# The first layer's down blocks: cast from DRAM to DRAM ahead of time, or cast on the way in and written back

## The chip, the cores and the metric

The kernel runs on all 8 cores of one Trainium2 chip. Each core takes two of the sixteen sequences and computes both layers for them; the cores exchange nothing, and each holds a copy of all weights in its own DRAM tensors. The metric is the device time of the slowest core in microseconds (us). Engines are named as in the profile: PE (matmul), PEld (weight load), DVE (vector), ACT (scalar), POOL (GpSimd) and SP. Here POOL and SP mostly issue DMAs. Only POOL's DMAs change the type of what they carry.

## The reference, cut to what matters

```python
def swiglu(h, w_gate, w_up, w_down):
    return (jax.nn.silu(h @ w_gate) * (h @ w_up)) @ w_down
...
    for layer in range(DEPTH):
        h = rmsnorm(x, mix_norm[layer])
        if layer % 2 == 0:
            p = h @ w_in_even[j]
            q, f_pre, i, g, u, v = jnp.split(p, even_splits, axis=-1)
            a_out = hgrn2(q, f_pre, i, g, lower_bounds[j], hgrn_gnorm[j])
            b_out = spatial_gating(jax.nn.gelu(u), jax.nn.gelu(v), ...)
            x = x + jnp.concatenate([a_out, b_out], axis=-1) @ w_out_even[j]
        else:
            ...
        h = rmsnorm(x, ffn_norm[layer])
        x = x + swiglu(h, ffn_gate[layer], ffn_up[layer], ffn_down[layer])
    return rmsnorm(x, final_norm)
```

D_MODEL is 1024, SEQ 2048, the hidden width of the SwiGLU 2816. All weights arrive in float32; the kernel multiplies in bfloat16.

## The kernel before

**Tiles and slots.** Activations lie with features on the partitions and 512 positions in a row. A core has 16 tiles: 8 of layer 0 (tile 0 to 7), then 8 of layer 1. The program is one list of steps that `slot_steps(s)` writes out for slots 0 to 17, and every engine walks the same list. Slot s holds the mixer of tile s and, woven into it, the feed-forward part of tile s-1. So slot 0 holds the mixer of tile 0 alone, and slot 1 the mixer of tile 1 with tile 0's output projection and feed-forward.

**Steps.** In a layer-0 mixer, `Pf`, `Pi`, `Pg`, `Pq`, `Pv` and `Pu` are the six parts of the input projection (k from 0 to 3 each), `kt`, `sp` and `po` the recurrence, and `z` the spatial gate. `y` (0 to 7) is the output projection; tile 0's runs at the start of slot 1, `y` 0 to 3 ahead of `Pf` of tile 1 and `y` 4 to 7 behind it. `F` (22 steps) is one 128-wide channel of gate and up, 16 matmuls of 512 columns; all F steps stand before the down projection `D`, which is 4 pairs of output chunks with 3 blocks each, 176 matmuls in all.

**Weights.** They come in blocks of 128 x 2048. Feed-forward blocks (`fblocks`: per tile 22 gate and up blocks, numbers 0 to 21, then 12 down blocks, numbers 22 to 33, of which each third has 1536 columns) go through a ring of five buffers, `wF`. Mixer blocks (`mblocks`, 16 in tile 0) go through another ring of five, `wM`. When the last matmul on a block is done, `refill` loads the block that stands five later into its buffer.

**The first tile.** DRAM holds the weights in float32 (`wffn`, `wmix`). For tile 0, POOL loads every block with a cast to bfloat16 into its ring buffer (L1764), and SP copies the buffer, once it has landed, to a bfloat16 tensor in DRAM (`keep`, L1886, into `wffnb` or `wmixb`). Tile 1 and all later tiles of layer 0 load from there, on SP's queue and without a cast. A buffer of tile 0 may be overwritten only when it has been used and also its copy to DRAM has landed: `wait_used` waits for `wF_kept` or `wM_kept`. So tile 0's ring turns in four legs, load, use, copy back, next load.

**Issue order.** POOL and SP issue in the order of the list, and a wait holds up all that stands behind it on that engine. POOL also loads the inputs (`sb_xn`, L1790, and `sb_xr`, L1799), stores the intermediate (`mid`, L1807), and casts layer 1's weights from DRAM to DRAM in slots 2 to 7, one block at each odd F step (`cast_next`, L1834). In slot 1 POOL has, one behind the other: the block for `y` 4 and 5, the first five feed-forward blocks (L1764), four loads of `sb_xn` for tile 2, and the block for `y` 6 and 7.

Of the kernel before, what the change touches and what calls it, by code (L numbers as in the profile page):

```python
# [22 lines left out]
NCH = DFF // 128  # L23
NC = D // 128
DOWN_K = (8, 8, 6)
NG = len(DOWN_K)
# [431 lines left out]
NBF = NCH + 4 * NG  # L458
# [28 lines left out]
def ffn_block(b):  # L487

    if b < NCH:
        ch = b // 2 * 2  # L490
        return WBLK, ("F", ch), ("F", ch + 1)
    q, kg = divmod(b - NCH, NG)
    return DOWN_K[kg] * 256, ("D", q, kg, 0), ("D", q, kg, 1)
# [25 lines left out]
def build_program():  # L519
# [13 lines left out]
    wffn_d = din("wffn", [2, NBF, 128, WBLK])  # L533
# [7 lines left out]
    with es:  # L541
# [3 lines left out]
        def semaphore(name):  # L545
            return es.enter_context(nc.semaphore(name))
# [16 lines left out]
        ring = pairs = 0  # L563
# [124 lines left out]
        wF_kept = [semaphore("wF%d_kept" % i) for i in range(NWF)]  # L688
        wM_kept = [semaphore("wM%d_kept" % i) for i in range(NWM)]
        w1_cast = semaphore("layer1_weights_cast")  # L690
        xn_in = [semaphore("xn%d_loaded" % i) for i in range(4)]
        xr_in = [semaphore("xr%d_loaded" % i) for i in range(4)]
        stored = [semaphore("xr%d_stored" % i) for i in range(4)]
# [73 lines left out]
        def loaded(order, units):  # L767

            counts = {}
            out = {}  # L770
            for i, (tile, b) in enumerate(order):
                sem = units[0 if tile == 0 else 1][i % len(units[0])]
                counts[sem] = counts.get(sem, 0) + 16
                out[tile, b] = (i % len(units[0]), (sem, counts[sem]))
            return out
# [939 lines left out]
        def wait_used(eng, ring, i):  # L1715

            if ring == "F":
                p, b = fblocks[i]
                _, _, final = ffn_block(b)
                if final[0] == "F":  # L1720
                    eng.wait_ge(*U[p, "gu"[b % 2], final[1]].full)
                else:
                    _, q, kg, _ = final
                    if kg == NG - 1:
                        eng.wait_ge(*U[p, "d", q, 1].full)
                    else:
                        eng.wait_ge(*down_done.at(p, q * (NG - 1) + kg))
                if p == 0:
                    eng.wait_ge(wF_kept[i % NWF], 16 * (i // NWF + 1))
            else:  # L1730
                s, b = mblocks[i]
                _, _, (what, k) = mixer_blocks(s)[b]
                if what == "cv" and b - 10 < NCVB - 1:
                    eng.wait_ge(*conv_used.at(s - NT, b - 10))
                else:
                    eng.wait_ge(*U[s, {"ga": ("gt", "a")[b % 2], "ur": "qb", "uq": "qn"}.get(what, what), k].full)
                if s == 0:
                    unit, count = kept_no[b]
                    eng.wait_ge(wM_kept[unit], 16 * count)

        def cast_on_load(ring, i):
            return (fblocks if ring == "F" else mblocks)[i][0] == 0

        def load(eng, ring, i):

            tile, b = (fblocks if ring == "F" else mblocks)[i]
            layer = tile // NT
            n = (ffn_block(b) if ring == "F" else mixer_blocks(tile)[b])[0]
            dst, (sem, _) = (fw if ring == "F" else mw)(tile, b)
            if tile == 0:  # L1750
                src = wffn_d[0, b] if ring == "F" else wmix_d[0][b]
            elif ring == "F":
                src = wffnb_d[layer, b]
                if layer == 0 and tile == 1:
                    first = fno[0, b]
                    eng.wait_ge(wF_kept[first % NWF], 16 * (first // NWF + 1))
            else:
                src = wmixb_d[layer][b]
                if layer == 0 and tile == 1:
                    unit, count = kept_no[b]  # L1760
                    eng.wait_ge(wM_kept[unit], 16 * count)
            if tile == NT:
                eng.wait_ge(w1_cast, 16 * (NBF + NBM[1]))
            eng.dma_start(out=dst[:, 0:n], in_=src[:, 0:n]).then_inc(sem, 16)  # L1764

        def refill(eng, ring, i, casting):
            n = NWF if ring == "F" else NWM
            if i + n < len(fblocks if ring == "F" else mblocks) and cast_on_load(ring, i + n) == casting:
                wait_used(eng, ring, i)
                load(eng, ring, i + n)  # L1770


        def pool_program(pool):
# [47 lines left out]
            def place_conv_result(s):  # L1821
# [3 lines left out]
                for a in range(4):  # L1825
                    for f in range(NPH):
                        pool.dma_start(out=czT[32 * a:32 * a + 32, :, f, :],
                                     in_=cvz[32 * f:32 * f + 32, a::4, :]).then_inc(conv_out, 16)

            def cast_next(p, ch):  # L1830
                if to_cast and 1 <= p < NT - 1 and ch % 2:
                    dst, src, n = to_cast.pop()
                    pool.wait_ge(*U[p, "u", ch].full)
                    pool.dma_start(out=dst[:, 0:n], in_=src[:, 0:n]).then_inc(w1_cast, 16)  # L1834
# [9 lines left out]
            for st in steps[4:]:  # L1844
# [16 lines left out]
                    pool.tensor_tensor(out=rstd16, in0=sumsq, in1=mhalf16, op=ALU.pow).then_inc(vrs.sem, 1)  # L1861
                for ring, i in block_steps(st)[1]:
                    refill(pool, ring, i, True)
                if what == "F":
                    cast_next(*st[1:])
                if st == ("Pu", 0, 3):
# [191 lines left out]
```

## Time and profile before

| | us |
|---|---|
| median of 3 runs | 3230.53 |
| lowest and highest run | 3226.17, 3746.5 |
| profiled execution, span on the slowest core (core 3) | 3219.6 |
| spans of the 8 cores in it | 3204.6 to 3219.6 |
| PE busy | 3055.6 (95%) |
| DVE busy | 1660.8 (52%) |
| ACT busy | 1332.5 (41%) |
| POOL busy | 326.4 (10%) |
| DMA moved | 612.55 MB, mean 190 GB/s |

The profile has a time for the profiled execution only as the span from its first to its last instruction, 3219.6 us; the lowest run and the median stand 6.6 and 10.9 us above it. The third run lies far from both and is left out of account. PE is busy nearly all the time. The page's row of 40 slices of 80 us shows where it is not: the first four slices, slots 0 and 1, stand at 4, 6, 9 and 8 tenths.

### The profile page before, as it was taken

The numbers are of one execution on the slowest core, as the hardware profiler recorded it, in microseconds if no ns is written. First come the engines' busy times: TensorE is split into PE (matmuls) and PEld (weight loads), VectorE is DVE, ScalarE is ACT, GpSimd is POOL, SyncE is SP. The second block draws the span as 40 slices with busy tenths as digits, with TensorE's granted clock in tenths as the row PEclk, the third lists the DMA queues.
The fourth block names the chain that finished last, engine by engine and source line by source line (L and its number), as shares of the span: only waits on it lengthen the run. The fifth ranks groups of instructions, "written<-read, shape, count | busy, mean of one in ns | idle before, by whom it ended". The sixth has DMA issues, their size and how long they took to land.

```text
span 3219.6 us, 49850 instructions; the slowest of 8 cores (3204.6 to 3219.6 us)
## 1 busy us (share of the span) xinstructions
PE 3055.6 (95%) x15833; PEld 1401.2 (44%) x15833; DVE 1660.8 (52%) x2576; ACT 1332.5 (41%) x1945; POOL 326.4 (10%) x573
## 2 busy tenths in 40 slices
PE   4698899999999999999999999999999999999998
PEld 1243344444444444444445444453444544445343
DVE  3753464546446464545454554646646456463543
ACT  4452352625345352534333444435434344443521
POOL 1111000000001001001111011110111101111000
PEclk9799999999999999999999999999999999999999
DMA  9789988687777778447566384662756637456234
GB/s 219 177 199 220 258 181 237 178 205 214 196 218 183 242 183 240 153 150 239 183 221 200 113 268 139 198 214 81 242 180 209 216 114 261 140 188 216 70 113 156
DMA packets 171497, 612.55 MB, mean 190 GB/s; under 512 B 22976, under 2 KB 23232, under 8 KB 170432
## 3 DMA queue, kind: packets, MB, share of 16 engines
q1 hardware_dynamic: 126000, 443.13, 42.9%
q0 software_dynamic: 45248, 166.23, 22.4%
q8 instruction: 140, 2.29, 0.3%
q14 instruction: 109, 0.89, 0.1%
HBM read 592.49 MB, written 88.34 MB: 211 GB/s over the span
## 4 chain that ended last, share of the span: by engine, by line
PE 67%; DVE 11%; DMA 7%; issue 7%; ACT 6%; DVEq 1%; ACTq 0%; POOL 0%; SPq 0%; POOLq 0%
PE ps L799 67%; DVE sb_arena L1353 4%; ACT sb_arena L1125 2%; ACT L1125 2%; DMA sb_wF<-wffn 2%; DMA sb_wM<-wmix 1%; DVE sb_ssum L1353 1%; DMA sb_xr<-mid 1%; DMA wffnb<-sb_wF 1%; DVE sb_hTF L1361 1%; ACT sb_sq L1125 1%; DVE sb_arena L1361 1%; DMA sb_wM<-wmixb 1%; DVE sb_mixT L1353 1%; DMA sb_xr<-x 1%
## 5 line engine op out<-in xcount | busy, mean ns | idle before, releaser
L799 PE MATMUL ps<-sb_hTF,sb_wF 128*128 128x512 bf16 x5632 | 1246.8, 379 | 26.8 <-ACT sb_gb L1125 10.3
L799 PEld LDWEIGHTS ps<-sb_hTF,sb_wF 128*128 128x128 bf16 x5632 | 542.3, 98 | 687.7 <-issue 54.8
L799 PE MATMUL ps<-sb_act,sb_wF 128*128 128x512 bf16 x2816 | 640.2, 382 | 17.0 <-DMA sb_wF<-wffn 13.5
L1353 DVE TENSOR_TENSOR sb_act<-sb_gb,ps 128x512 bf16<-128x512 bf16 x352 | 241.0, 686 | 577.9 <-PE ps L799 388.2
L1125 ACT ACTIVATE sb_arena<-ps 128x512 bf16<-128x512 f32 (+4 forms) x584 | 389.6, 707 | 343.6 <-PE ps L799 313.1
L799 PE MATMUL ps<-sb_hTm,sb_wM 128*128 128x512 bf16 x1920 | 433.1, 383 | 23.0 <-DMA sb_wM<-wmix 11.1
L1353 DVE TENSOR_TENSOR sb_arena<-sb_arena 128x512 f32<-128x512 f32 (+12 forms) x430 | 359.3, 852 | 138.4 <-ACT sb_arena L1125 107.3
L799 PEld LDWEIGHTS ps<-sb_act,sb_wF 128*128 128x128 bf16 x2816 | 267.2, 98 | 351.0 <-issue 50.9
L1125 ACT ACTIVATE sb_gb<-ps 128x512 bf16<-128x512 f32 x352 | 206.7, 595 | 462.9 <-PE ps L799 455.5
L1125 ACT ACT_TABLE_LOAD x166 | 213.0, 1283 | 442.4 <-PE ps L799 422.3
L1353 DVE TENSOR_TENSOR sb_xr<-ps,sb_xr 128x512 f32<-128x512 f32 x240 | 163.3, 688 | 348.6 <-PE ps L799 332.1
L799 PEld LDWEIGHTS ps<-sb_hTm,sb_wM 128*128 128x128 bf16 x1920 | 187.8, 98 | 257.4 <-issue 40.7
L799 PE MATMUL ps<-sb_arena 128*128 128x512 bf16 (+7 forms) x1728 | 244.6, 288 | 15.8 <-DVE sb_arena L1353 8.5
L799 PE MATMUL ps<-sb_mixT,sb_wM 128*128 128x512 bf16 x1024 | 232.7, 387 | 16.9 <-DVE sb_mixT L1353 10.9
L1353 DVE TENSOR_TENSOR sb_ssum<-sb_ssum,sb_sq 128x512 f32<-128x512 f32 x240 | 165.0, 687 | 52.9 <-ACT sb_sq L1125 45.8
L1125 ACT ACTIVATE sb_arena<-sb_arena 128x512 f32<-128x512 f32 (+4 forms) x208 | 142.8, 717 | 107.8 <-DVE sb_arena L1353 97.2
L799 PEld LDWEIGHTS ps<-sb_arena 128*128 128x128 bf16 (+1 forms) x1728 | 114.4, 96 | 157.1 <-issue 88.7
L1125 ACT ACTIVATE sb_sq<-sb_xr 128x512 f32<-128x512 f32 x176 | 107.3, 626 | 179.0 <-DVE sb_ssum L1353 110.8
L799 PEld LDWEIGHTS ps<-sb_mixT,sb_wM 128*128 128x128 bf16 x1024 | 101.3, 99 | 144.4 <-issue 29.4
L1353 DVE TENSOR_TENSOR sb_arena<-ps,sb_arena 128x512 bf16<-128x512 f32 (+2 forms) x112 | 86.9, 798 | 127.3 <-PE ps L799 82.1
L799 PE MATMUL ps<-sb_arena,sb_wM 128*128 128x128 bf16 (+1 forms) x1408 | 131.9, 248 | 6.3 <-DVE sb_arena L1353 3.3
L1125 ACT ACTIVATE sb_sq<-sb_xn 128x512 f32<-128x512 f32 x144 | 84.9, 621 | 118.6 <-DVE sb_ssum L1353 73.7
(86 smaller groups left out, 1698.4 us busy)
## 6 DMA issues: line engine op xcount, KB each, us to landing
sb_wF<-wffnb SPq DMA_DIRECT2D x450, 512.0 KB, 4.5
sb_wM<-wmixb SPq DMA_DIRECT2D x280, 512.0 KB, 5.6
sb_wF<-wffnb SPq DMA_DIRECT2D x60, 384.0 KB, 3.7
sb_xn<-mid POOLq DMA_DIRECT2D x36, 512.0 KB, 15.0
sb_xn<-x POOLq DMA_DIRECT2D x32, 512.0 KB, 15.9
sb_xr<-x POOLq DMA_DIRECT2D x32, 512.0 KB, 11.8
mid<-sb_xr POOLq DMA_DIRECT2D x32, 512.0 KB, 5.7
sb_wF<-wffn POOLq DMA_DIRECT2D x30, 512.0 KB, 12.6
```

What stands on the lines that cost most here:

```text
L799: return pe.matmul(out, lhsT=lhsT, rhs=rhs, start=st, stop=sp, skip_group_check=True)
L1125: return act.activation(out=out, in_=in_, func=func, **kw)
L1353: return dve.tensor_tensor(out=out, in0=in0, in1=in1, op=op)
L1361: return dve.scalar_tensor_tensor(out=out, in0=in0, scalar=scalar, in1=in1, op0=op0, op1=op1)
```

## The change

The 12 down blocks of layer 0 no longer take tile 0's way. POOL casts them from `wffn` to `wffnb` with 12 DMAs that touch no buffer of the core, three behind each of four steps of slot 0: `Pq` 3, `Pg` 3, `Pv` 1 and `Pv` 3 (`cast_down`). Tile 0 loads its down blocks like every later tile, from `wffnb` on SP's queue; the wait for `down_cast` asks that all 12 casts have landed. SP copies no down block back, and the five refills that overwrite down blocks of tile 0 wait for no copy. The 22 gate and up blocks stay as they were.

```diff
--- before.py
+++ after.py
@@ -688,6 +688,7 @@
         wF_kept = [semaphore("wF%d_kept" % i) for i in range(NWF)]
         wM_kept = [semaphore("wM%d_kept" % i) for i in range(NWM)]
         w1_cast = semaphore("layer1_weights_cast")
+        down_cast = semaphore("layer0_down_cast")
         xn_in = [semaphore("xn%d_loaded" % i) for i in range(4)]
         xr_in = [semaphore("xr%d_loaded" % i) for i in range(4)]
         stored = [semaphore("xr%d_stored" % i) for i in range(4)]
@@ -769,7 +770,7 @@
             counts = {}
             out = {}
             for i, (tile, b) in enumerate(order):
-                sem = units[0 if tile == 0 else 1][i % len(units[0])]
+                sem = units[0 if tile == 0 and (order is mblocks or b < NCH) else 1][i % len(units[0])]
                 counts[sem] = counts.get(sem, 0) + 16
                 out[tile, b] = (i % len(units[0]), (sem, counts[sem]))
             return out
@@ -1725,7 +1726,7 @@
                         eng.wait_ge(*U[p, "d", q, 1].full)
                     else:
                         eng.wait_ge(*down_done.at(p, q * (NG - 1) + kg))
-                if p == 0:
+                if cast_on_load("F", i):
                     eng.wait_ge(wF_kept[i % NWF], 16 * (i // NWF + 1))
             else:
                 s, b = mblocks[i]
@@ -1739,7 +1740,8 @@
                     eng.wait_ge(wM_kept[unit], 16 * count)
 
         def cast_on_load(ring, i):
-            return (fblocks if ring == "F" else mblocks)[i][0] == 0
+            tile, b = (fblocks if ring == "F" else mblocks)[i]
+            return tile == 0 and (ring == "M" or b < NCH)
 
         def load(eng, ring, i):
 
@@ -1747,11 +1749,13 @@
             layer = tile // NT
             n = (ffn_block(b) if ring == "F" else mixer_blocks(tile)[b])[0]
             dst, (sem, _) = (fw if ring == "F" else mw)(tile, b)
-            if tile == 0:
+            if cast_on_load(ring, i):
                 src = wffn_d[0, b] if ring == "F" else wmix_d[0][b]
             elif ring == "F":
                 src = wffnb_d[layer, b]
-                if layer == 0 and tile == 1:
+                if tile == 0:
+                    eng.wait_ge(down_cast, 16 * (NBF - NCH))
+                elif tile == 1 and b < NCH:
                     first = fno[0, b]
                     eng.wait_ge(wF_kept[first % NWF], 16 * (first // NWF + 1))
             else:
@@ -1826,6 +1830,11 @@
                     for f in range(NPH):
                         pool.dma_start(out=czT[32 * a:32 * a + 32, :, f, :],
                                      in_=cvz[32 * f:32 * f + 32, a::4, :]).then_inc(conv_out, 16)
+
+            def cast_down(q):
+                for b in range(NCH + q * NG, NCH + q * NG + NG):
+                    n = ffn_block(b)[0]
+                    pool.dma_start(out=wffnb_d[0, b, :, 0:n], in_=wffn_d[0, b, :, 0:n]).then_inc(down_cast, 16)
 
             def cast_next(p, ch):
                 if to_cast and 1 <= p < NT - 1 and ch % 2:
@@ -1861,6 +1870,9 @@
                     pool.tensor_tensor(out=rstd16, in0=sumsq, in1=mhalf16, op=ALU.pow).then_inc(vrs.sem, 1)
                 for ring, i in block_steps(st)[1]:
                     refill(pool, ring, i, True)
+                for q, at in enumerate((("Pq", 0, 3), ("Pg", 0, 3), ("Pv", 0, 1), ("Pv", 0, 3))):
+                    if st == at:
+                        cast_down(q)
                 if what == "F":
                     cast_next(*st[1:])
                 if st == ("Pu", 0, 3):
```

On POOL, in the middle of slot 0. `sb_wM` are mixer blocks, here those for `Pu` and for `y` 0 to 3, and `sb_wF` the first feed-forward blocks. Before:

```order
L1764 DMA sb_wM0<-wmix0 128x2048 [waits bank5_full,wM0_kept]
L1764 DMA sb_wM1<-wmix0 128x2048 [waits bank7_full,wM1_kept]
L1764 DMA sb_wM2<-wmix0 128x2048 [waits bank5_full,wM2_kept]
L1764 DMA sb_wM3<-wmix0 128x2048 [waits bank7_full,wM3_kept]
L1859 TENSOR_SCALAR sb_arena<-sb_arena 128x16 [waits setup_dve,v_var]
L1861 TENSOR_TENSOR sb_arena<-sb_arena 128x16 [waits pool_step]
L1764 DMA sb_wM1<-wmix0 128x2048 [waits bank7_full,wM1_kept]
L1764 DMA sb_wF0<-wffn 128x2048
```

Now:

```order
L1768 DMA sb_wM0<-wmix0 128x2048 [waits bank5_full,wM0_kept]
L1768 DMA sb_wM1<-wmix0 128x2048 [waits bank7_full,wM1_kept]
L1837 DMA wffnb<-wffn 16x16384 x2
L1837 DMA wffnb<-wffn 128x1536
L1768 DMA sb_wM2<-wmix0 128x2048 [waits bank5_full,wM2_kept]
L1837 DMA wffnb<-wffn 16x16384 x2
L1837 DMA wffnb<-wffn 128x1536
L1837 DMA wffnb<-wffn 16x16384 x2
L1837 DMA wffnb<-wffn 128x1536
L1768 DMA sb_wM3<-wmix0 128x2048 [waits bank7_full,wM3_kept]
L1837 DMA wffnb<-wffn 16x16384 x2
L1837 DMA wffnb<-wffn 128x1536
```

Three casts (`wffnb<-wffn`) now stand ahead of the block for `y` 0 and 1, nine ahead of that for `y` 2 and 3, and all twelve ahead of the block for `y` 4 and 5, the feed-forward blocks and everything else that POOL issues for slot 1. The nine have only one wait between them.

On SP, at the end of slot 1's F steps. Here `wffnb<-sb_wF` is a copy back; in the first list the copies are those of blocks 16 to 21, then of the first six down blocks. Before:

```order
L1886 DMA wffnb<-sb_wF1 128x2048 [waits wF1_cast]
L1886 DMA wffnb<-sb_wF2 128x2048 [waits wF2_cast]
L1886 DMA wffnb<-sb_wF3 128x2048 [waits wF3_cast]
L1886 DMA wffnb<-sb_wF4 128x2048 [waits wF4_cast]
L1886 DMA wffnb<-sb_wF0 128x2048 [waits wF0_cast]
L1886 DMA wffnb<-sb_wF1 128x2048 [waits wF1_cast]
L1886 DMA wffnb<-sb_wF2 128x2048 [waits wF2_cast]
L1886 DMA wffnb<-sb_wF3 128x2048 [waits wF3_cast]
L1886 DMA wffnb<-sb_wF4 128x1536 [waits wF4_cast]
L1886 DMA wffnb<-sb_wF0 128x2048 [waits wF0_cast]
L1886 DMA wffnb<-sb_wF1 128x2048 [waits wF1_cast]
L1886 DMA wffnb<-sb_wF2 128x1536 [waits wF2_cast]
```

Now, again from the copy of block 16 on:

```order
L1898 DMA wffnb<-sb_wF1 128x2048 [waits wF1_cast]
L1898 DMA wffnb<-sb_wF2 128x2048 [waits wF2_cast]
L1768 DMA sb_wF2<-wffnb 128x2048 [waits bank3_full,wF2_kept,layer0_down_cast]
L1898 DMA wffnb<-sb_wF3 128x2048 [waits wF3_cast]
L1898 DMA wffnb<-sb_wF4 128x2048 [waits wF4_cast]
L1768 DMA sb_wF3<-wffnb 128x2048 [waits bank2_full,wF3_kept,layer0_down_cast]
L1768 DMA sb_wF4<-wffnb 128x1536 [waits bank3_full,wF4_kept,layer0_down_cast]
L1898 DMA wffnb<-sb_wF0 128x2048 [waits wF0_cast]
L1898 DMA wffnb<-sb_wF1 128x2048 [waits wF1_cast]
L1768 DMA sb_wF0<-wffnb 128x2048 [waits bank2_full,wF0_kept,layer0_down_cast]
L1768 DMA sb_wF1<-wffnb 128x2048 [waits bank3_full,wF1_kept,layer0_down_cast]
L1768 DMA sb_wF2<-wffnb 128x1536 [waits down_block_used,layer0_down_cast]
```

The loads of the down blocks have moved from POOL to SP, where each waits for its buffer ahead of the next copies back: the first one, for the last F step that uses block 17 and for that block's copy, stands ahead of the copies of blocks 18 and 19.

## Rows read from the trace of the kernel before

**Rows 1.** Span and mean granted TensorE clock, by core.

```profile
core 0: 3204.8 us, clock 0.988
...
core 3: 3219.6 us, clock 0.986
```

**Rows 2.** Timeline of PE, core 3, end of slot 1: start, duration, count, [idle before <-releaser].

```profile
282.90 5.34 PE L799 MATMUL ps<-sb_hTF,sb_wF 128*128 128x512 bf16 x24 [1.48 <-DMA sb_wF<-wffn]
288.08 3.62 PE L799 MATMUL ps<-sb_act,sb_wF 128*128 128x512 bf16 x16
...
329.71 7.89 PE L799 MATMUL ps<-sb_act,sb_wF 128*128 128x512 bf16 x28 [4.31 <-DMA sb_wF<-wffn]
...
343.40 2.75 PE L799 MATMUL ps<-sb_act,sb_wF 128*128 128x512 bf16 x12 [1.68 <-DMA sb_wF<-wffn]
345.99 4.26 PE L799 MATMUL ps<-sb_hTm,sb_wM 128*128 128x512 bf16 x19
```

**Rows 3.** The same timeline at tile 2's down projection, slot 3.

```profile
677.54 38.15 PE L799 MATMUL ps<-sb_act,sb_wF 128*128 128x512 bf16 x176
715.53 7.07 PE L799 MATMUL ps<-sb_hTm,sb_wM 128*128 128x512 bf16 x32
```

**Rows 4.** Chain of waits, core 3, 245 to 350 us: start, duration, what.

```profile
281.48 11.56 DMA sb_wF<-wffn
...
293.11 10.95 DMA wffnb<-sb_wF
...
328.85 14.42 DMA sb_wF<-wffn
```

**Rows 5.** Timeline of POOL's DMA issues, core 3, slots 0 and 1.

```profile
75.81 0.53 POOL L1764 DMA_DIRECT2D sb_wM<-wmix  x1 [3.26 <-DMA wmixb<-sb_wM]
79.72 0.53 POOL L1764 DMA_DIRECT2D sb_wM<-wmix  x1 [3.38 <-DMA wmixb<-sb_wM]
101.69 0.53 POOL L1764 DMA_DIRECT2D sb_wM<-wmix  x1 [21.45 <-PE ps L799]
...
116.96 2.65 POOL L1764 DMA_DIRECT2D sb_wF<-wffn  x5
135.24 2.11 POOL L1790 DMA_DIRECT2D sb_xn<-x  x4 [15.62 <-DVE sb_hTm L1361]
137.32 0.56 POOL L1764 DMA_DIRECT2D sb_wM<-wmix  x1
...
276.77 0.53 POOL L1764 DMA_DIRECT2D sb_wF<-wffn  x1 [4.57 <-DMA wffnb<-sb_wF]
...
328.85 0.53 POOL L1764 DMA_DIRECT2D sb_wF<-wffn  x1 [2.58 <-DMA wffnb<-sb_wF]
```

**Rows 6.** Timeline of PE, core 3, tile 0's output projection at the start of slot 1.

```profile
129.73 9.98 PE L799 MATMUL ps<-sb_mixT,sb_wM 128*128 128x512 bf16 x32 [8.58 <-DVE sb_mixT L1353]
...
154.50 6.10 PE L799 MATMUL ps<-sb_mixT,sb_wM 128*128 128x512 bf16 x16 [4.43 <-DMA sb_wM<-wmix]
```

**Rows 7.** By stretch: length, PE, PEld, DVE, ACT, POOL busy, PE clock, DMA share, GB/s.

```profile
88.00:104.00 16.00, 12.28 (x99) 5.85 (x97) 12.97 (x20) 8.89 (x14) 0.53 (x1) 0.79 0.05 5
104.00:120.00 16.00, 9.82 (x50) 4.36 (x50) 7.55 (x25) 12.24 (x22) 6.92 (x8) 0.96 0.76 237
120.00:154.50 34.50, 20.93 (x84) 8.80 (x85) 24.19 (x36) 11.24 (x16) 2.64 (x5) 0.75 1.01 219
252.00:346.00 94.00, 75.07 (x316) 30.89 (x316) 28.21 (x43) 12.43 (x19) 10.57 (x20) 0.95 1.01 215
360.00:380.00 20.00, 18.67 (x87) 8.33 (x86) 14.28 (x25) 8.73 (x14) 0.00 (x0) 1.00 1.01 337
```

**Rows 8.** DMA queues, 640.4 to 649.4 us: packets, MB written, share of the stretch.

```profile
q0 software_dynamic: 32, 0.52, 31.9%
```

**Rows 9.** The same for 469.8 to 475 us, one cast beside plain loads.

```profile
q0 software_dynamic: 18, 0.52, 93.1%
q1 hardware_dynamic: 301, 1.08, 71.2%
```

## The prediction

> **What bounds the kernel now.** The spans by core come first: they lie between 3204.8 and 3219.6 us, and the slowest, core 3, is the one read here [rows 1]. PE bounds the run as a whole, so only stretches in which PE waits can give anything. The chain of waits names one that the change touches, the last 90 us of slot 1. From 281 us on it is not made of matmuls at all but of one buffer of the `wF` ring going round: a cast load of 11.56 us, its copy back of 10.95 us, and so on to a last load of 14.42 us that lands as PE starts its last block [rows 4]. One turn is about 23 us and the ring has five buffers, so tile 0 gets a block each 4.6 us, where PE wants one each 3.45 us (16 matmuls at 0.216 us, from 38.0 us for 176 [rows 3]). The DMA engines are full, share 1.01 from 252 to 346 us [rows 7].
>
> PE's timeline gives the loss. Tile 0's down projection begins at 288.08 and the next work at 345.99, 57.9 us; pauses like 4.31 and 1.68 us ended by `sb_wF<-wffn` stand in it [rows 2]. Tile 2's, with nothing to wait for, takes 677.54 to 715.53, 38.0 us [rows 3]. The difference, 19.9 us, is all that faster down blocks can give in that part.
>
> The stretch into which the casts go is the other half. Slot 0 is no idle place for DMA: the share is 1.01 from 120 to 154.5 us, and only 0.05 from 88 to 104 and 0.76 from 104 to 120 [rows 7]. At its end PE waits as well: `y` 6 and 7 begin at 154.50 after a wait of 4.43 us for `sb_wM<-wmix` [rows 6]. POOL issued that block at 137.32, behind five cast loads from 116.96 and four loads of `sb_xn` from 135.24, and it landed 17 us later [rows 5, 6].
>
> **Part 1, the down phase.** The 12 cast loads from 276.77 to 328.85 [rows 5] and their 12 copies go; 12 plain loads on SP's queue come. A buffer now turns in three legs without the copy, and the traffic of the phase falls to plain loads, the copies of the last gate and up blocks, and the stores of the intermediate. Plain blocks are what tile 2 lives on with no wait [rows 3]. The head of the phase is the doubtful part, because SP's loads wait ahead of copies. The load of block 22 waits for the copy of block 17, which in the trace let POOL go at 276.77 [rows 5]. Only behind it do the copies of 18 and 19 go out, some 5 to 8 us later than now; with no cast behind block 21 in the queue they should land by 284, blocks 23 and 24 be issued then and land by 288, and the copies of 20 and 21, issued at 284 too, free the next two buffers at 288. PE needs block 22 at 288.1, 23 at 291.5, 24 at 295 and 25 at 297.6. I take no wait there: 57.9 becomes 38.0, a gain of **19.9 us**. The other end is that each of blocks 23 to 25 comes some 2 to 3 us late, a gain of 12.
>
> **Part 2, the end of F.** PE waits 1.48 us for block 21 at 282.90 [rows 2]. The delayed copies leave its cast load more of the engines: **1.5 us** gained, between 0 and 1.5.
>
> **Part 3, the casts in slot 0.** POOL's own issue time is nothing (half a microsecond each, as for its loads [rows 5], on an engine that waits 21.45 us ahead of 101.69). The wait for `down_cast` costs nothing either: it is asked at some 277 us, more than 100 us after the casts. What costs is DMA time ahead of the last `y` block. 12 casts are 11 full ones by size (8, and 4 of three quarters). One such cast took 31.9% of 9.0 us, 2.9 us of all 16 engines, in a loose stretch [rows 8], and 93.1% of 5.2 us, 4.8 us, beside plain loads that themselves showed 71.2% [rows 9]. The two sum to far more than 100%, so they overlap and the 4.8 is too much for what a cast takes from others. I take 3.0, near the loose one, since POOL's queue is otherwise mostly alone there: 33 us. The free time between 88 and 120 is 0.95 x 16 + 0.24 x 16 = 19 us [rows 7], and the casts, issued from 76 us on, are queued through all of it. What remains, 33 - 19 = 14 us, pushes back whatever stands behind, since from 120 us on nothing is free. The blocks for `Pu` are queued ahead of the casts, and those for `y` 0 to 3, issued at 79.72 and 101.69 [rows 5], have until 129.73 [rows 6]; with 20 us of casts and more ahead they land by some 100 and 122. The last `y` block lands at 168.5 instead of 154.5. PE waits for it with nothing else to do (the steps are in order), so **14 us** are lost. All of slot 1 shifts with it, and no free DMA time after 154 wins it back, for each later load is released by PE's own progress.
>
> **Part 4, the clock.** After the wait of 4.43 us the 16 matmuls of `y` 6 and 7 take 6.10 us where 3.45 is usual [rows 6], so part of them ran at the lower of the two clocks, 1.2 against 2.4 GHz; the mean granted clock from 120 to 154.5 us is 0.75 [rows 7]. A wait of 18 us can hold it there a little longer: **1 us** lost, between 0 and 3.
>
> **Sum.** -19.9 - 1.5 + 14 + 1 = -6.4 us on a span of 3219.6, 3213.2. The median stands 10.9 us above that span; I keep it: 3224.1. This is 0.2%, inside the 2% that a measurement of this kernel can tell from no change.
>
> **A rule beside the trace.** The stretch from 360 to 380 us, all plain traffic at a full share, moved 337 GB/s [rows 7]. A cast from DRAM to DRAM reads 1.05 MB and writes 0.52 MB, 1.57 MB on DRAM's side; at 337 GB/s it would be 4.7 us. Against that speaks the stretch from 469.8 to 475 us, in which a whole cast and 1.08 MB of plain loads [rows 9], 2.65 MB on DRAM's side, went through in 5.2 us, 510 GB/s. The Trainium skill, page "DMA: Bandwidth & Descriptors", section "Bandwidth", says that with both cores of an HBM domain streaming each gets about half, some 358 GB/s; by an estimate from it a cast is 4.4 us, the part 48 us, the loss 29 us and the net 9 us slower. By that rule the trace agrees in the first stretch and disagrees in the second.
>
> **The rivals.**
> - *The casts cost little.* If a cast mostly fits beside other transfers, as [rows 9] suggest, it takes under 2 us of the engines, 11 x 1.8 = 20 us, and the free 19 us swallow them. The delay is 1 us: -21.4 + 1 = -20, a time of 3210. For it speaks the sum of 164% there; against it that nine casts in a row have only each other and few plain transfers to overlap with.
> - *Slower: the last `y` block becomes the worse wait.* All eight cores cast at the same moment and DRAM sets the pace, 4.8 us each as the upper row has it [rows 9]: 53 - 19 = 34 us of delay at 154.50, +34 + 1 - 21.4 = +14, a time of 3244. It turns from gain to loss at a cast of (21.4 - 1 + 19) / 11 = 3.6 us.
> - *SP's queue starves the head of the down phase.* The copies of blocks 18 to 21 stand behind waits. If they land 4 us later each than I reckoned, the gain is 12, and -12 + 14 + 1 = +3: 3234. The order of SP's rows speaks for it, the emptied DMA engines against it.
> - *The change does nothing*, because the waits for down blocks are for something else: the chain [rows 4] excludes it nearly.
>
> **How the numbers follow.** Forecast 0.42, casts cheap 0.25, the slower rival 0.20, SP's queue 0.13. The predicted time is the forecast's, 3224. The range runs from below the cheap casts to the dear ones: low 3204, as the cheap case may reach 3210 with 6 us of spread between runs, high 3246. No case comes near 64 us, the 2%, in either direction: faster by over 2% 0.01, within 2% 0.97, slower by over 2% 0.02.
>
> **What the profile of the changed kernel would show.** Part 1: the down projection of tile 0 in 38 to 40 us, no pause ended by `sb_wF` above 1 us; a pause at blocks 23 to 25 would show SP's queue. Part 3: a DMA share near 1 from 88 us to beyond 150, `y` 6 and 7 starting near 168 after a wait near 18 us; a wait under 8 or over 30 us would show that the price of a cast is wrong. Part 4: those 16 matmuls in 6 to 8 us. The prediction fails if the first projections of slot 0 or `y` 0 to 5 come to wait as well, or if the slots behind do not simply shift.

## The result and the profile after

The change made the kernel slightly slower. The median of the 6 runs after is 3289.29 us (3246.06 to 3468.89) against 3228.35 us before (6 runs, 3225.09 to 3746.5). In some executions, three of the six after, one or both dies run at a lower clock: medians and ranges below are of all runs, ratios of the undisturbed ones alone (here 3246.06, 3248.52 and 3254.76 us), and of the run with small packets, whose trace is of a disturbed execution, core 3 is given beside core 4, because it kept its clock (0.99 from 200 to 280 us, core 4 0.81). The ratio is 1.0063, 95% interval 1.0047 to 1.0079, some 20 us. That is within 2%, yet clear of the noise and in the other direction than the forecast, which was a gain of 6 us; all three runs lie above 3246, the top of its range.

The spans by core of the profiled execution after (3254.76 us), which answer to [rows 1]. Core 4 is the slowest and is the one read below; core 3 is the one of the rows of before, and where a number is set against those rows, core 3 or the same core before is given too.

```profile
core 3: 3225.5 us, clock 0.985
core 4: 3253.2 us, clock 0.981
```

PE's timeline at tile 0's output projection, core 4, which answers to [rows 6]:

```profile
130.12 6.24 PE L800 MATMUL ps<-sb_mixT,sb_wM 128*128 128x512 bf16 x16 [8.58 <-DVE sb_mixT L1354]
139.75 6.54 PE L800 MATMUL ps<-sb_mixT,sb_wM 128*128 128x512 bf16 x16 [3.39 <-DMA sb_wM<-wmix]
...
161.00 6.16 PE L800 MATMUL ps<-sb_mixT,sb_wM 128*128 128x512 bf16 x16 [6.79 <-DMA sb_wM<-wmix]
194.70 6.37 PE L800 MATMUL ps<-sb_mixT,sb_wM 128*128 128x512 bf16 x16 [27.54 <-DMA sb_wM<-wmix]
```

The same core before:

```profile
150.47 5.16 PE L799 MATMUL ps<-sb_mixT,sb_wM 128*128 128x512 bf16 x16 [2.71 <-DMA sb_wM<-wmix]
```

Three of the four `y` blocks are now waited for, and the last starts at 194.70, 44 us later than before on this core, after a wait of 27.54 us where 2.71 stood. On core 3 it starts at 193.75, 39 us later than in [rows 6]. The same timeline at the end of slot 1, which answers to [rows 2], on core 4 and then on core 3:

```profile
326.31 38.69 PE L800 MATMUL ps<-sb_act,sb_wF 128*128 128x512 bf16 x176
364.84 2.54 PE L800 MATMUL ps<-sb_hTm,sb_wM 128*128 128x512 bf16 x11
```

```profile
317.98 5.34 PE L800 MATMUL ps<-sb_hTF,sb_wF 128*128 128x512 bf16 x24 [1.37 <-DMA sb_wF<-wffn]
323.16 38.15 PE L800 MATMUL ps<-sb_act,sb_wF 128*128 128x512 bf16 x176
361.14 7.07 PE L800 MATMUL ps<-sb_hTm,sb_wM 128*128 128x512 bf16 x32
```

All 176 matmuls of the down projection stand in one row without a pause: 38.5 us on core 4, and on core 3 38.0 us from 323.16 to 361.14, where [rows 2] took 57.9. So both halves of the change show, each in its place, and the bad one is the larger.

POOL's issues, core 4, which answer to [rows 5]:

```profile
77.85 1.50 POOL L1837 DMA_DIRECT2D wffnb<-wffn  x3
81.24 0.56 POOL L1768 DMA_DIRECT2D sb_wM<-wmix  x1 [1.89 <-DMA wmixb<-sb_wM]
81.79 3.02 POOL L1837 DMA_DIRECT2D wffnb<-wffn  x6
102.23 0.57 POOL L1768 DMA_DIRECT2D sb_wM<-wmix  x1 [17.43 <-PE ps L800]
102.80 1.49 POOL L1837 DMA_DIRECT2D wffnb<-wffn  x3
...
154.20 0.62 POOL L1768 DMA_DIRECT2D sb_wM<-wmix  x1 [45.02 <-DMA wmixb<-sb_wM]
154.82 2.85 POOL L1768 DMA_DIRECT2D sb_wF<-wffn  x5
157.62 2.15 POOL L1794 DMA_DIRECT2D sb_xn<-x  x4
159.70 0.61 POOL L1768 DMA_DIRECT2D sb_wM<-wmix  x1
```

Nine casts go out within 7 us and three more at 102.80. The block for `y` 4 and 5, issued ahead of 116.96 before [rows 5], goes out at 154.20, after 45.02 us of waiting for a copy back. The chain of waits shows why it is so long (start, duration, what):

```profile
102.22 30.56 DMA wmixb<-sb_wM
...
132.90 0.32 SPq L1768
...
133.31 20.35 DMA wmixb<-sb_wM
...
159.70 34.87 DMA sb_wM<-wmix
```

Two copies back stand one behind the other on SP, with the load of tile 1's next block into the first buffer between them (the `SPq` row). With the DMA engines full of casts they take 30.56 and 20.35 us, where in the kernel before SP's copies to `wmixb` and loads from it took 3.2 to 9.4 us on this core between 90 and 170 us, and then the last `y` block takes 34.87 us to land. The stretches, core 4, which answer to [rows 7] (same columns):

```profile
88.00:104.00 16.00, 12.35 (x95) 5.79 (x94) 13.15 (x21) 8.79 (x14) 1.77 (x4) 0.80 1.04 128
104.00:120.00 16.00, 10.35 (x61) 4.68 (x57) 7.55 (x26) 11.85 (x21) 3.91 (x3) 0.95 0.98 128
120.00:154.50 34.50, 20.44 (x68) 7.68 (x68) 19.20 (x31) 6.49 (x11) 0.30 (x1) 0.68 0.90 161
154.50:195.00 40.50, 6.46 (x17) 2.23 (x18) 10.39 (x16) 6.40 (x9) 5.80 (x11) 0.60 0.93 208
```

The share stood at 0.05 from 88 to 104 us before; now it is 0.9 or more up to 195 us. The GB/s here count what is written; from 88 to 120 us it is 128, so the engines are full but deliver little.

To see where the time stays, the start of the same matmul can be compared in two traces, core by core. The mean over the 8 cores of (after minus before) is +41.2 us at `y` 6 and 7 (35 to 46), +19.8 behind tile 0's down projection (14 to 28) and +28.9 at the end (6 to 46). I call this the shift below and give it for each run in the same order. The difference of the first two, -21.4, is what the down phase and all that lies between `y` 6 and 7 and it gave; at the first matmul of the down projection the shift is +40.0, so some 20 of the 21.4 us come from the down phase. The last 9 us come and go in slots that the change does not touch, with a spread of 40 us between cores, and I read nothing into them.

### The profile page after: what moved, and what is told of

Same layout as the page of the kernel before. It is cut to its first block, busy times and chain, and to the rows that moved or that the text cites. A ratio compares the mean times of both kernels' runs of the same rounds, so it can differ in the third digit from the quotient of the medians.

```text
span 3253.2 us, 49826 instructions; the slowest of 8 cores (3225.5 to 3253.2 us)
## 1 busy us (share of the span) xinstructions
PE 3058.7 (94%) x15833; PEld 1402.2 (43%) x15833; DVE 1661.2 (51%) x2576; ACT 1332.4 (41%) x1945; POOL 326.6 (10%) x573
## 4 chain that ended last, share of the span: by engine, by line
PE 66%; DMA 10%; DVE 10%; issue 7%; ACT 6%; DVEq 1%; POOL 0%; ACTq 0%; SPq 0%; POOLq 0%
PE ps L800 65%; DVE sb_arena L1354 4%; ACT sb_arena L1126 2%; ACT L1126 2%; DMA sb_xr<-mid 2%; DMA sb_wM<-wmix 2%; DMA wmixb<-sb_wM 2%; DMA sb_wF<-wffnb 2%; DMA sb_wM<-wmixb 1%; DVE sb_ssum L1354 1%; DVE sb_hTF L1362 1%; ACT sb_sq L1126 1%; DMA wffnb<-sb_wF 1%; DVE sb_arena L1362 1%; DVE sb_mixT L1354 1%
## 5 line engine op out<-in xcount | busy, mean ns | idle before, releaser
L800 PE MATMUL ps<-sb_hTm,sb_wM 128*128 128x512 bf16 x1920 | 432.6, 382 | 22.8 <-DMA sb_wM<-wmix 10.1
L800 PE MATMUL ps<-sb_arena 128*128 128x512 bf16 (+7 forms) x1728 | 244.5, 288 | 15.5 <-DVE sb_arena L1354 8.5
## 6 DMA issues: line engine op xcount, KB each, us to landing
sb_xn<-mid POOLq DMA_DIRECT2D x36, 512.0 KB, 15.9
```

The lines of the kernel that those rows point to most:

```text
L800: return pe.matmul(out, lhsT=lhsT, rhs=rhs, start=st, stop=sp, skip_group_check=True)
```

## The experiments

Two theories stood at the start: that the casts' packets of 32 KB hold up everything else that shares the engines with them (theory A), or that the casts are simply that much work (theory B). Times are given as median and range, ratios against the kernel before.

**The same change with casts in packets of 4 KB.** A target whose rows are not contiguous makes each full cast 128 packets of 4 KB in place of 16 of 32 KB. The four casts of 1536 columns go out as 128 packets of 3 KB in either version.

```diff
+    wdown_d = nc.dram_tensor("wdown", [NBF - NCH, 128, WBLK + 128], BF16, kind="Internal").ap()
...
-                    pool.dma_start(out=wffnb_d[0, b, :, 0:n], in_=wffn_d[0, b, :, 0:n]).then_inc(down_cast, 16)
+                    pool.dma_start(out=wdown_d[b - NCH, :, 0:n], in_=wffn_d[0, b, :, 0:n]).then_inc(down_cast, 16)
```

> The same twelve casts at the same places, but into a DRAM tensor whose rows are padded by 128 elements, so that each cast goes out as 128 packets of 4 KB in place of 16 of 32 KB. Theory A (a plain transfer of 8 packets per DMA engine takes turns with packets of 32 KB, so copies back of 1.6 us of work took 30.56 and 20.35 us in the changed kernel, and POOL stood 45 us for the second): the copies back land within 12 us, POOL's 45 us wait falls below 25, y 6 and 7 start at 165 to 175 in place of 194.7, and the ratio to the kernel before is 0.996 to 1.000. Theory B (the casts simply bring about 5 us of DMA work each, whatever their packets, all cores casting at once): y 6 and 7 start at 185 to 195, the ratio stays at 1.005 to 1.008.

Measured: 3263.06 us (3254.0 to 3565.24), ratio 1.0081, interval 1.0056 to 1.0106. Shift at `y` 6 and 7 +42.1. POOL's and PE's timeline on core 4:

```profile
142.26 0.63 POOL L1769 DMA_DIRECT2D sb_wM<-wmix  x1 [31.63 <-DMA wmixb<-sb_wM]
...
147.69 0.54 POOL L1769 DMA_DIRECT2D sb_wM<-wmix  x1
```

```profile
195.99 4.43 PE L801 MATMUL ps<-sb_mixT,sb_wM 128*128 128x512 bf16 x10 [28.24 <-DMA sb_wM<-wmix]
```

The copies back did come through sooner and POOL was free 12 us earlier, yet the last `y` block landed no sooner (195.99 against 194.70): it was issued at 147.69 and took 48 us. Core 3 shows the same: POOL free at 135.88 instead of 152.35, the last block used at 195.18 instead of 193.75. Packet size moves who waits where; it does not move the end. POOL's queue, 88 to 100 us, core 4 (packets, MB written, share of the stretch):

```profile
q0 software_dynamic: 396, 1.31, 98.9%
```

POOL's queue is alone here and fills the engines, almost wholly with casts. For each byte written to DRAM as bfloat16 two were read as float32, so 1.31 MB are 3.93 MB on DRAM's side in 12 us, 328 GB/s, or 4.8 us for a cast of 1.57 MB. That is the price of the slower rival.

The Trainium skill, page "DMA: Bandwidth & Descriptors", section "Queues, rings and completion order", says that a DMA engine takes turns between queues packet by packet, which would let large packets crowd out a queue of small ones. By that rule the trace agrees for the copies back (30.56 and 20.35 us beside large packets, 21.02 and 17.66 beside small ones), and with twelve casts it is no part of the loss.

**The casts alone.** The kernel before, plus the 12 casts into a tensor that nobody reads.

```diff
+                    pool.dma_start(out=spare_d[b, :, 0:n], in_=wffn_d[0, b, :, 0:n]).then_inc(down_cast, 16)
```

> The kernel before with the twelve casts added, at the same places and in the same packets, into a tensor that nobody reads; tile 0's down blocks are loaded with a cast and copied back as before. It prices part 3 of the prediction alone. Both theories: y 6 and 7 at 190 to 196 in place of 154.5, that is 38 to 42 us later, and since nothing is given back the ratio is 1.010 to 1.014 (32 to 45 us). If part of the delay is swallowed later in slot 1, less.

Measured: 3285.12 us (3269.32 to 3744.97), ratio 1.0162, interval 1.006 to 1.0264. Shift +42.1, +44.2, +45.5. PE, core 4:

```profile
194.06 6.19 PE L801 MATMUL ps<-sb_mixT,sb_wM 128*128 128x512 bf16 x15 [30.13 <-DMA sb_wM<-wmix]
```

The casts by themselves bring the whole delay of the change, as expected, and nothing wins it back.

**The down loads alone.** No cast; the first layer's down blocks are loaded from `wmixb`, which holds mixer weights in bfloat16, so the first layer's down projections use other weights and the output is not the reference's.

```diff
-                src = wffnb_d[layer, b]
+                src = wmixb_d[0][b - NCH] if layer == 0 and b >= NCH else wffnb_d[layer, b]
```

> No casts at all: layer 0's down blocks are loaded by every tile as plain bfloat16 blocks from wmixb0, which SP has written in slot 0, so the first layer multiplies by other weights of the same shapes in its down projections, and the output is not the reference's. It prices parts 1 and 2 alone. Both theories: tile 0's down projection in 38 to 39 us, y 6 and 7 at 154 as before, 20 to 25 us less in all, ratio 0.992 to 0.994. A ratio at 1.000 would say that the gain of the down phase is lost again in later slots.

Measured: no ratio can be given; the lowest of 4 runs is 3211.3 us, the lowest of before beside it 3226.33. Shift +3.3, -16.6, -13.3: the step from the first to the second is -19.9 us. At the end 13 us are left where 20 to 25 were expected. With the previous run, +42.1 and -19.9 make +22, beside the +19.8 of the full change behind the down phase. The two halves add up within some 2 us.

**Six casts in place of twelve.** The last six down blocks only, three behind `Pq` 3 and three behind `Pg` 3; the first six keep the old way.

```diff
-                for q, at in enumerate((("Pq", 0, 3), ("Pg", 0, 3), ("Pv", 0, 1), ("Pv", 0, 3))):
+                for at, blocks in ((("Pq", 0, 3), range(28, 31)), (("Pg", 0, 3), range(31, 34))):
```

> Six casts in place of twelve, in packets of 32 KB: the last six down blocks, three casts behind Pq 3 and three behind Pg 3 of slot 0; the first six down blocks are loaded with a cast and copied back as before. Theory A (packets): the casts are over by about 112 us, just as SP's copies of 102 us go out, POOL's wait for the copy falls below 25 us, y 6 and 7 at 160 to 168, down phase half cured (about 46 us), ratio 0.997 to 1.000. Theory B (amount): six casts of 5 us less 19 us free leave about 9 us, y 6 and 7 at 164, and half of the gain, ratio 0.998 to 1.000. It tells the two apart less than the copies' landing times in it do: 20 us and more for A wherever they meet casts, under 15 for B.

Measured: 3245.96 us (3242.28 to 3765.45), ratio 1.0021, interval 0.9999 to 1.0043. Shift +19.1, +15.5, +19.5. Half the casts bring nearly half the delay. Ahead of the down projection the shift is +21.1, so the down phase with half its blocks still in the slow ring gains some 6 us. Both theories had missed: they put `y` 6 and 7 at 160 to 168 us and the ratio at 1.000 or below, and on core 4 it started at 173.0. Of SP's transfers to and from `wmixb` the slowest took 21.1 us and the median 10.7, so the sign that was to tell the two theories apart came out mixed.

**Twelve plain copies in place of the casts.** From here on the question was what a cast's work consists of: bytes read and written in DRAM, or the DMA engines' own handling. The kernel before, plus 12 DRAM-to-DRAM copies of 512 KB in float32, 0.52 MB read and 0.52 MB written, to spare. They write as much as a cast and read half.

```diff
+                    pool.dma_start(out=spare_d[b], in_=x_d[5 + t, :, 2 * c:2 * c + 2, :]).then_inc(down_cast, 16)
```

> The kernel before with twelve plain float32 copies of 512 KB from DRAM to DRAM (pieces of the input, into a tensor that nobody reads) where the casts-only kernel had its twelve casts: 0.52 MB read and 0.52 MB written each, against 1.05 and 0.52. Theory B1 (DRAM sets the pace when all cores stream: 4.8 us for a cast of 1.57 MB, 3.2 us for 1.05 MB): a copy costs 3.2 us, 12 of them 38, less the free 19, and y 6 and 7 start 19 to 23 us later than before, at 174 to 178; in the stretch from 88 to 100 us some 160 GB/s are written. Theory B2 (the DMA engines' own work on what is read or cast sets the pace): a plain copy costs 1.2 to 1.6 us as a plain load does, 12 of them hide in the free 19 us, y 6 and 7 start at 154 to 158, and 300 GB/s or more are written in that stretch.

Measured: 3249.41 us (3244.36 to 3670.74), ratio 1.0071, interval 1.0049 to 1.0094. Shift +24.7, +26.7, +28.3. POOL's queue, 90 to 100 us, core 3, and PE on that core:

```profile
q0 software_dynamic: 486, 1.77, 96.0%
```

```profile
178.99 3.42 PE L801 MATMUL ps<-sb_mixT,sb_wM 128*128 128x512 bf16 x8 [30.23 <-DMA sb_wM<-wmix]
```

1.77 MB written are 3.54 MB on DRAM's side in 10 us, 354 GB/s. (The cast load of the block for `y` 2 and 3 runs among the copies; it too has two bytes on DRAM's side for each one written.) That is near theory B1, which foresaw 160 GB/s written where B2 wanted 300. In [rows 7] plain traffic moved 337. Writing plainly, POOL's queue thus delivers 177 GB/s and casting 109, but counted on DRAM's side all three kinds run at 328 to 354.

Is it the casting that is dear? The trace of the kernel before has the same cast without a write to DRAM: from 120 to 140 us, core 3, POOL's queue alone carries cast loads from DRAM into buffers.

```profile
q0 software_dynamic: 846, 3.09, 101.9%
```

3.09 MB written as bfloat16 are 6.18 MB read in 20 us, 309 GB/s, or 3.4 us for a block. A cast from DRAM to DRAM has the same bytes to read and to convert; what it has more is the 0.52 MB written to DRAM, and it takes 4.8. So it is the bytes on DRAM's side that count, and not the casting.

**All twelve casts in slot 1.** Behind the last `y` block's load, three each after `Pi`, `Pg`, `Pq` and `Pv` 3 of tile 1.

```diff
-                for q, at in enumerate((("Pq", 0, 3), ("Pg", 0, 3), ("Pv", 0, 1), ("Pv", 0, 3))):
+                for q, at in enumerate((("Pi", 1, 3), ("Pg", 1, 3), ("Pq", 1, 3), ("Pv", 1, 3))):
```

> The changed kernel with all twelve casts moved behind the load of the last y block, three each behind Pi 3, Pg 3, Pq 3 and Pv 3 of slot 1, each time once PE has finished that step. Theory B (the amount of DMA work ahead of the down phase counts, wherever it stands): y 6 and 7 start at 154 as before, but the casts' 53 to 60 us, less some 13 us free between 160 and 188, come on top of the gate and up loads, so the down phase starts 35 to 45 us late and slot 1 ends 15 to 25 us later than before; ratio 1.004 to 1.008, as for the changed kernel. Theory C (the place was at fault: the casts hit the start of slot 1, where PE stands for one block): here they run beside work, slot 1 ends earlier than before, ratio 0.993 to 0.998.

Measured: 3244.51 us (3240.03 to 3739.42), ratio 1.0054, interval 1.0029 to 1.0078. Shift +0.1 at `y` 6 and 7, +40.2 ahead of the down projection, +20.1 behind it, +19.2 at the end. PE, core 3:

```profile
155.17 5.16 PE L800 MATMUL ps<-sb_mixT,sb_wM 128*128 128x512 bf16 x15 [5.89 <-DMA sb_wM<-wmix]
...
232.56 3.57 PE L800 MATMUL ps<-sb_hTF,sb_wF 128*128 128x512 bf16 x8 [30.57 <-DMA sb_wF<-wffn]
...
267.31 3.57 PE L800 MATMUL ps<-sb_hTF,sb_wF 128*128 128x512 bf16 x8 [12.81 <-DMA sb_wF<-wffn]
```

The `y` block is on time, and the same work comes back as two waits for gate and up blocks. The down phase starts 40 us late, within the 35 to 45 of theory B. The loss is one of amount, not of place; slot 1 has no more room than slot 0.

**Three casts.** The last three down blocks only, behind `Pg` 3 of slot 0: as much as the free time there should hold.

```diff
+                for at, blocks in ((("Pg", 0, 3), range(31, 34)),):
```

> Three casts only, behind Pg 3 of slot 0, for the last three down blocks; the other nine are loaded with a cast and copied back as before. By theory B 2.75 casts of 5.2 us are 14 us and fit into the 16 free us from 88 to 104: y 6 and 7 at 154 to 158. The gain is three blocks of the down phase, 2 to 5 us. Ratio 0.998 to 1.001.

Measured: 3219.07 us (3212.61 to 3745.51), ratio 0.9968, interval 0.9944 to 0.9992. Shift +0.4, -6.9, -9.3. PE, core 3:

```profile
151.26 5.30 PE L801 MATMUL ps<-sb_mixT,sb_wM 128*128 128x512 bf16 x16 [4.45 <-DMA sb_wM<-wmix]
```

The wait of [rows 6] is unchanged. Three casts are free, and the three blocks and their copies that leave the slow ring shorten the down phase by 7 us, more than the 2 to 5 expected. Of the versions that compute the reference this is the only one whose interval lies below the kernel before, by 0.3%.

**Three casts in slot 0 and three in slot 1.** Three more than fit, elsewhere.

```diff
+                for at, blocks in ((("Pg", 0, 3), range(28, 31)), (("Pi", 1, 3), range(31, 34))):
```

> Six casts, each three in a stretch with free DMA time: three behind Pg 3 of slot 0 (88 to 104 us), three behind Pi 3 of slot 1 (160 to 188 us, 13 us free). By theory B nearly all is hidden: y 6 and 7 at 154 to 158, gate and up blocks up to 3 us late, the down phase 6 to 10 us shorter. Ratio 0.996 to 0.999, a version that beats both. By theory A (packets of 32 KB hold up plain loads) SP's block loads for Pg to Pv of slot 1 come 10 us late, and the ratio is 1.000 to 1.003.

Measured: 3231.16 us (3220.95 to 3695.78), ratio 1.0014, interval 0.998 to 1.0047. Shift +2.6, +2.3, +5.5, and +9.8 ahead of the down projection (-3 to 22 by core). On the mean the three in slot 1 delay the F steps by 7 us and the down phase gives 7 back: they cost what they bring, and the version that was to beat both did not.

**Six and three casts in packets of 4 KB.** The six-cast run had delayed `y` 6 and 7 by some 10 us more than the 9 expected of its amount, so both small versions were run with the padded target of the first experiment.

> The last six down blocks cast in slot 0 as in the run with six casts, but in packets of 4 KB of target instead of 32 KB. Amount of DRAM traffic alone: six casts of about 4.8 us are 29 us, of which 19 are free, so the last y block starts 8 to 12 us later than before, at 162 to 167 us, and the kernel ends within 0.3% of before. Packet size matters at this number of casts: the block of y 4 and 5 is issued at about 118 us instead of 129, and the last y block at 162 to 167. Packet size does not matter: both as in the run with six large-packet casts, 129 and 173 us, ratio about 1.002.

Measured, six: 3236.39 us (3232.03 to 3761.33), ratio 1.0026, interval 1.0004 to 1.0047; shift +15.9, +10.1, +10.7. The stretch from 80 us to the start of `y` 6 and 7 on core 4 (length, busy times, clock, DMA share, GB/s), for six large, six small and three large casts, and for the full change:

```profile
80.00:173.00 93.00, 46.15 (x247) 20.41 (x248) 56.38 (x101) 35.91 (x57) 10.07 (x14) 0.72 0.95 175
```

```profile
80.00:167.60 87.60, 46.02 (x246) 20.30 (x247) 54.39 (x98) 35.52 (x56) 10.08 (x14) 0.73 0.97 182
```

```profile
80.00:148.90 68.90, 43.88 (x247) 19.84 (x242) 47.32 (x85) 33.52 (x53) 10.08 (x14) 0.82 0.97 198
```

```profile
80.00:194.70 114.70, 51.65 (x246) 21.31 (x247) 57.40 (x102) 36.67 (x58) 15.30 (x24) 0.70 0.97 174
```

And in the kernel before:

```profile
80.00:150.50 70.50, 45.89 (x247) 20.25 (x248) 48.48 (x87) 34.20 (x54) 10.10 (x14) 0.79 0.77 174
```

Length times share is the engines' busy time up to the last `y` block: 54.3 us before (16.2 us of the stretch are free), 66.8 with three casts, 88.4 and 85.0 with six, 111.3 with twelve. Per full-size cast (2.75, 5.5 and 11 of them) that is 4.6, 6.2, 5.6 and 5.2 us. The longer stretches also hold more of SP's transfers, which before stood behind the last `y` block: SP's queue moves 5.18 MB in the stretch before, 5.21 with three casts, 6.28 and 6.14 with six, 6.79 in the full change. At the 337 GB/s of [rows 7] that is 3 to 5 us, and without it a cast costs by estimate 5.6, 5.1 and 4.7 us with six large, six small and twelve. Small packets left 2.6 us of the stretch unused instead of 4.7 and gave 3 us of the shift; the ratio of the two kernels to the one before is the same within the intervals. They came nowhere near the 162 to 167 us that the amount alone foresaw for `y` 6 and 7: 167.6 on this core, 169.5 on core 3.

> The last three down blocks alone, in packets of 4 KB of target. Amount: three casts of 4.8 us fit into the free 19 us, so y 6 and 7 start at 149 to 155 us as before, the down phase of the first tile is 3 to 5 us shorter, and the ratio is 0.996 to 0.998, as with the three large-packet casts (0.9968). If large packets cost anything beside their bytes here, this run is 1 to 3 us faster than that one; if small ones cost more descriptors' work, as much slower.

Measured, three: 3266.74 us (3213.67 to 3749.28), ratio 0.9981, interval 0.9956 to 1.0005; shift +0.4, -5.7, -5.2. Not to be told from the three large-packet casts, nor with certainty from the kernel before.

## Why the prediction was wrong

**The reading of the bound** held. The chain of copies and cast loads at the end of slot 1 was the wait that the change removes, and the free time in slot 0 was where the casts went.

**Part 1, the down phase,** was right: on core 3, 57.9 us became 38.0, the number foreseen, with no wait for blocks 23 to 25. SP's queue did not starve the head.

**Part 2, the end of F,** came out in the sum and not in itself. Both parts together gave 21.4 us in the full change, exactly as forecast, and 19.9 with the loads alone. But on core 3 the wait for block 21, which was to go, is still 1.37 us where 1.48 stood; what gave the 1 us beside the down phase is not shown, and that the sum came out to the tenth is luck.

**Part 3, the casts in slot 0, is the step that failed,** by its price. It took 3.0 us for a cast, 33 us in all, 14 of them behind the free time. The delay was 41.2 us; with the 19 free us of the forecast that is (41.2 + 19) / 11 = 5.5 us a cast, with the 16.2 of core 4 5.2. Some 4.8 of it are the cast itself, as POOL's queue alone shows; the rest is by estimate SP's transfers that now run ahead of the last `y` block, a term that the forecast did not have. The mechanism and its main wait were as foreseen: a full share from 88 us on and `y` 6 and 7 waiting for `sb_wM<-wmix`. But `y` 2 to 5 waited too, 3.39 and 6.79 us, which the prediction itself had named as a sign of its failing. Two readings led to the 3.0.

- [rows 8], 31.9% of 9.0 us in a loose stretch, were taken as near a cast's price. They say what a cast took there, not what it takes in slot 0, where every core has the same casts to do; the full stretches of the runs gave 4.8 us and more. The 4.8 us of [rows 9] were the price near the truth, and I had discounted them.
- [rows 9] seemed to show 2.65 MB in 5.2 us, 510 GB/s, and spoke against a limit near 337. That stretch was too short for what it held. The same cast's line of issues reads 10.8 us from issue to landing:

```profile
wmixb<-wmix POOLq DMA_DIRECT2D x1, 512.0 KB, 10.8
```

Issued at 469.82, it landed at 480.6, 5.6 us behind the end of the stretch, but its 16 packets of 32 KB are counted in it whole. Over 464 to 480 us the same queues read:

```profile
q0 software_dynamic: 63, 1.05, 48.2%
q1 hardware_dynamic: 486, 1.80, 40.9%
```

That is two casts (3.15 MB on DRAM's side) and 1.80 MB of loads in 16 us, 309 GB/s at a share of 89%. The 510 GB/s were not there.

A weaker form of the contradiction was. The cast that POOL issued at 453.70 landed at 461.7, and from 457.6 to 461.4 us, at a share of 0.99, the queues read:

```profile
q0 software_dynamic: 32, 0.52, 78.4%
q1 hardware_dynamic: 47, 0.13, 20.1%
```

That is the whole cast and 0.13 MB of loads, 1.70 MB on DRAM's side in 3.8 us, 447 GB/s; the cast took 78.4% of 3.8 us, 3.0 us. So 3.0 was a true price, as in [rows 8], but one of slot 2 and later. In slot 0, where all eight cores have the same casts to do, it was 4.8. That the other cores make the difference is the likely reading, and no run shows it. The step from the one place to the other had no ground, and a row against it lay at hand: right behind the place of the casts, from 120 to 140 us, the cast loads of the kernel before already took 3.4 us each, and a cast to DRAM has more to move.

**The slower rival was what happened.** It said that DRAM sets the pace at 4.8 us a cast, 34 us of delay, 3244 us; measured were 41 us and 3246 to 3255 us. It was given 0.20. The 4.8 us were right, and of the 7 us of delay beyond its 34 some 5 would be SP's transfers, by the estimate above. The casts that cost little (0.25) are excluded by the run with the casts alone.

The Trainium skill, page "DMA: Bandwidth & Descriptors", section "Bandwidth", has some 358 GB/s for a core when both cores of an HBM domain stream. By that rule the traces agree: 309, 328, 337 and 354 GB/s in full stretches of four kinds of traffic; the 447 GB/s of the short stretch lie above it, and no trace shows what the other core of the pair did then. The prediction had put it aside on the strength of [rows 9].

**What the prediction did not see at all** is the chain on SP. It expected the blocks for `y` 0 to 3 to land by 100 and 122 us; PE could begin `y` 2 and 3 only at 139.75, and two copies in series held POOL until 154.20. The run with small packets shows that this chain was not what set the end in the full change: with POOL free at 142 us the last block landed at the same time.

**Part 4, the clock,** was of no weight. The 16 matmuls of `y` 6 and 7 took 6.37 us instead of 5.16 on core 4, but 5.29 instead of 6.10 on core 3, below the 6 to 8 foreseen. The longer wait did not make them slower on both, and the 1 us was not there.

**Open.** Whether the 309 to 354 GB/s are the limit of the DRAM that two cores share or of one core's own path. The 447 GB/s of one core in 3.8 us speak against its own path, but all runs used all eight cores, and no run with one of a pair idle was made. Six casts delay `y` 6 and 7 by 19.1 us in large and 15.9 in small packets, where the line through three (+0.4) and twelve (+41.2) gives 14; DMA time left unused while POOL waits for a copy (4.7 and 2.6 us of the stretch) may be part of it, and no run shows that.

## What to carry to other kernels

A transfer from DRAM to DRAM is to be priced by the bytes that it reads plus the bytes that it writes, at the rate that all traffic of the core reaches together when every core is busy; here 1.57 MB for a cast of one block, three times what a later load of it moves. A price read where a core casts now and then (3.0 us) did not hold where all cores cast in a row (4.8 us); take it from a full stretch at the place itself. Before moving such work ahead of time, add up the free DMA time of the place in microseconds of that rate and move only as much as fits: three casts in 16 us gained 0.3%, twelve lost 0.6%. When two stretches of a trace disagree about a rate, compare their length with the time that one transfer takes to land, and count only transfers that begin and end inside.

## What the runs showed of the hardware

- POOL's queue alone wrote 109 GB/s when casting float32 to bfloat16 and 177 GB/s when copying, both with the DMA engines at a share of 0.96 or more: the share says that the engines are occupied, not that they move much. The sum of bytes read from DRAM and written to it per time was nearly the same, 328 and 354 GB/s. Cast loads into a buffer, which write nothing to DRAM, wrote 155 GB/s and read 309 at a share of 1.02.
- A cast of 512 KB of target from DRAM to DRAM held the engines for 3.0 us in a stretch of slot 2 (447 GB/s on DRAM's side for 3.8 us), and took 4.8 us in slot 0, where all cores cast one block behind the other.
- Copies back of 512 KB from a buffer to DRAM took 30.56 and 20.35 us beside casts in packets of 32 KB. Beside casts in packets of 4 KB they took 21.02 and 17.66 us, and POOL's wait for the second fell from 45.02 to 31.63 us, with no gain at the end.
